# Constants loaded beside the first projection, keys turned a turn ahead, and eight quarters of projection moved from the merge to the routing

### Which function is being tuned?

```python
xn = rms_norm(h, norm_mix)
qa, ka, va, qb, kb, vb, ga, gb = split(xn @ w_in)            # w_in 1024 x 5120
# branch A: 4 heads, differential attention, T5 bias by distance (32 buckets, max 128)
p = softmax(q1 @ k1 * scale + bias) - lam * softmax(q2 @ k2 * scale + bias)
lam = exp(sum(lambda_q1 * lambda_k1)) - exp(sum(lambda_q2 * lambda_k2)) + 0.2
o_a = rms_norm(p @ va, subln_g) * (1 - lam_init)
# branch B: 8 heads, stick-breaking attention, key strictly before query
h = h + (sigmoid(ga) * (o_a @ w_pa) + sigmoid(gb) * (o_b @ w_pb)) @ w_o
# PEER: 8 heads, product keys 2 x 128, top 16 of each, top 16 of the pairs
q = rms_norm(h, norm_ffn) @ w_q
s = q @ sub_keys                                               # (8, 2, 128, 64)
idx, g = top_16_pairs(s)                                       # 128 experts of 16384 per token
h = h + sum_k g * gelu(xn . u_tab[idx]) * v_tab[idx]           # rows of 1024 floats
y = rms_norm(h, norm_final)
```

### What was edited?

Four things change.

- The constant stage is gone. ScalarE's queue issues the loads of the constants at the start of the projection stage, while x and the weights are loaded by the sync engine; the products, transposes and copies that built the constants stand between the projection units. The bias slabs are 512 columns wide instead of 1024 (`SLAB`), the lines they are cut from 640 instead of 2048 (`LINE`), each turned by one product instead of two.
- Columns qa and qb of tile 0 stay on the chip (in the room of the final gain) and are turned from there in turn 0; the final gain is loaded in turn 1.
- From tile 3 on, the keys of a tile are turned at beats 105 to 109 of the turn before, beside its routing. On ScalarE, the copies that take turned blocks (keys, queries, probabilities) are pieces of their own, mostly one beat after TensorE's transposes, and the two halves of the queries are turned two beats apart.
- In turn 0, the eight quarters at beats 62, 65, ... 83 (the merge) are gone, and the quarters from beat 85 on are 34 instead of 26. The later quarters keep their places.

```diff
-    dist_d = dram("dist_d", (HA + 1, RELW))
-    slab_d = dram("slab_d", (HA + 1, P, SEQ))
+    dist_d = dram("dist_d", (HA + 1, LINE))
+    slab_d = dram("slab_d", (HA + 1, P, SLAB))
...
-        with ExitStack() as stage:
-            def sb(name, shape, dt=F32):
-                return stage.enter_context(nc.sbuf_tensor(name, shape, dt))
-
-            hot = sb("hot", [BUCKETS + 2, RELW])
-            table = sb("table", [BUCKETS + 2, HA + 1])
-            dist = sb("dist", [HA + 1, RELW])
...
 # projection stage, GpSimd
+                    pool.memset(ident[:], 0.0).then_inc(s_zero, 1)
...
+                    pool.wait_ge(s_dcopy, 2)
+                    pool.dma_start(dist_d[:, :], dist).then_inc(s_store, 16)
+                    pool.wait_ge(s_store, 16)
+                    for j in range(NSL):
+                        load_climb(pool, j)
 # projection stage, ScalarE, ahead of root(0)
+                    act.dma_start(gain_mix[:], a["norm_mix"][0:1, :].broadcast_to([P, D])).then_inc(s_gain, 16)
+                    act.dma_start(hot, a["distance_onehot"][:, SLAB_AT:SLAB_AT + LINE]).then_inc(s_tab, 16)
+                    act.dma_start(table[0:BUCKETS, 0:HA], a["rel_bias"], allow_slow_non_contiguous=True).then_inc(s_tab, 16)
+                    act.dma_start(table[0:BUCKETS, HA:HA + 1], a["mask_rows"][0:BUCKETS, HA:HA + 1],
+                                  allow_slow_non_contiguous=True).then_inc(s_tab, 16)
+                    act.dma_start(table[BUCKETS:BUCKETS + 2, :], a["mask_rows"][BUCKETS:BUCKETS + 2, :]).then_inc(s_tab, 16)
+                    for c in range(2):
+                        act.dma_start(subk[:, :, c, :], a["peer_sub_keys"][0, :, c].rearrange("h n e -> n h e")).then_inc(s_subk, 16)
+                    for n, name in enumerate(("lambda_q1", "lambda_k1", "lambda_q2", "lambda_k2")):
+                        act.dma_start(lams[:, n, :], a[name][0:1, :].broadcast_to([P, 64])).then_inc(s_lam, 16)
+                    act.dma_start(gain_sub[:], a["subln_gain"][0:1, :].broadcast_to([P, P])).then_inc(s_gsub, 16)
                     root(0)
                     root(1)
 # projection stage, TensorE, behind product(n) and turn_x(n + 1)
-                        if n in FLIP_AT:
-                            flip_rows(FLIP_AT.index(n))
+                        if n % FIRST == FIRST - 1:
+                            if c == 0:
+                                bias_lines()
+                            if c == 1:
+                                turn_sub_keys()
+                            if 0 <= c - FLIP_AT < NSL:
+                                flip_rows(c - FLIP_AT)
 # turns
-            quarter_beats = [b for b in range(2, MERGE_AT, 2)] + [b for b in range(MERGE_AT, KEYS_AT, 3)] + [b for b in range(KEYS_AT, KEYS_AT + 26)]
+            quarter_beats = [b for b in range(2, MERGE_AT, 2)] + [b for b in range(KEYS_AT, KEYS_AT + 34)]
-            at(0, "keys")
-            at(0, "queries")
+            for g in range(2):
+                at(0, "keys", 0, g)
+                at(0, "take_keys", 0, g)
+            for g in range(2):
+                at(2 * g, "queries", g)
+                at(2 * g + 1, "take_queries", g)
...
                 at(b + 7, "turn", u, 0, 0)
+                at(b + 8, "take_turn", u, 0, 0)
                 at(b + 8, "turn", u, 0, 1)
+                at(b + 9, "take_turn", u, 0, 1)
...
+            for g in range(2):
+                at(KEYS_AT + 20 + 3 * g, "keys", 1, g)
+                at(KEYS_AT + 21 + 3 * g, "take_keys", 1, g)
+
+            def turned_now(t, ahead):
+                return FIRST <= t + ahead < NPT and (t + ahead >= TURNED_EARLY) == bool(ahead)
...
-                for n, col in enumerate((QA, QB)):
+                for n, col in enumerate((QA, QB) if t else ()):
...
-                    pe.wait_ge(s_qin, t * 32 + 32)
-                    pe_rows(pe, o_sb)
+                    if t:
+                        pe.wait_ge(s_qin, t * 32)
+                    pe_four(pe, o_sb if t else gain_fin, which[0])
...
-                        act.wait_ge(s_bq, NQ)
+                            act.wait_ge(s_bq, 4 * (1 + max(n for n in range(len(B_UNITS)) if B_UNITS[n][1] == u - 1)))
```

More of the change, by code:

```diff
@@ L39 @@
 TD = 8
-SLABW = 2 * SEQ - P
+SLAB = 512
+SLAB_AT = SEQ - SLAB
+LINE = SLAB + P
 PAGES = 2
@@ L59 @@
 KEYS_AT = 85
+TURNED_EARLY = 3
 FIRST = 2
@@ L131, in build @@
         eps_t = keep("eps_t", [P, 1])
-        one_t = keep("one_t", [P, 1])
         subkT = keep("subkT", [P, PH, 2 * P])
         half_scale = keep("half_scale", [P, 2])
-        with ExitStack() as stage:
-            def sb(name, shape, dt=F32):
-                return stage.enter_context(nc.sbuf_tensor(name, shape, dt))
-            hot = sb("hot", [BUCKETS + 2, RELW])
-            table = sb("table", [BUCKETS + 2, HA + 1])
-            dist = sb("dist", [HA + 1, RELW])
[L144 to L239, removed]
@@ L246, in build @@
         s_out = semaphore("kv_out")
-        s_gain = semaphore("t_gain")
+        s_gffn = semaphore("t_gain_ffn")
+        s_gfin = semaphore("t_gain_fin")
         s_bw = [semaphore(f"b_w{n}") for n in range(4)]
@@ L266, in xT_of @@
             if t < NPT - 1:
-                first = (FIRST + 1 + t - FIRST) * P
+                first = (t + 1) * P
                 return keyT[:, k0:k1, first:first + P]
@@ L303, in build @@
             xn = [sb("xn", [P, D])[:], val[:, NPT - 1, :]]
-            sq = val[:, FIRST, :]
-            climb, slab = (val[:, n:n + 2, :] for n in (FIRST + 1, FIRST + 3))
+            sq = val[:, 2, :]
+            slab = val[:, 3:6, :].rearrange("p a (b c) -> p (a b) c", c=SLAB)
+            hot = val[0:BUCKETS + 2, 6, 0:LINE]
+            lams = gain_ffn[:, 0:256].rearrange("p (n e) -> p n e", e=64)
+            prod = gain_ffn[:, 256:384].rearrange("p (n e) -> p n e", e=64)
+            dist = gain_ffn[0:HA + 1, 384:384 + LINE]
+            subk = keyT[:, :, FIRST * P:(FIRST + 1) * P].rearrange("p h (c e) -> p h c e", c=2)
+            table = sb("table", [BUCKETS + 2, HA + 1])
+            dots = sb("dots", [P, 2])
+            expd = sb("expd", [P, 2])
+            diff = sb("diff", [P, 1])
             flip = sb("flip", [P, P])
@@ L325, in build @@
             s_st = [semaphore(f"p_st{n}") for n in range(3)]
-            s_climb = [semaphore(f"k_climb{n}") for n in range(2)]
+            s_climb = semaphore("k_climb")
+            s_gain = semaphore("c_gain")
+            s_gsub = semaphore("c_gsub")
+            s_lam = semaphore("c_lam")
+            s_subk = semaphore("c_subk")
+            s_tab = semaphore("c_tab")
+            s_ident = semaphore("c_ident")
+            s_eps = semaphore("c_eps")
+            s_zero = semaphore("c_zero")
+            s_dot = semaphore("c_dot")
+            s_exp = semaphore("c_exp")
+            s_link = semaphore("c_link")
+            s_dist = semaphore("c_dist")
+            s_dcopy = semaphore("c_dcopy")
+            s_skT = semaphore("c_skT")
+            s_skc = semaphore("c_skc")
+            s_store = semaphore("c_store")
             s_flip = semaphore("k_flip")
@@ L329, in build @@
             s_slab = semaphore("k_slab")
-            s_slab_out = [semaphore(f"k_slab_out{n}") for n in range(2)]
+            s_slab_out = semaphore("k_slab_out")
             s_kT = semaphore("k_kT")
@@ L336, in build @@
             NU = NCH * FIRST
-            passing = [n for n in range(NU) if n // FIRST not in (2, 5)]
-            FLIP_AT = (4, 6, 8, 10, 12)
-            SLAB_OUT_AT = (6, 8, 10, 12, 14)
+            direct = [n for n in range(NU) if n // FIRST in (2, 5)]
+            asked = [n for n in range(NU) if n // FIRST in (0, 3) and n % FIRST == 0]
+            passing = [n for n in range(NU) if n not in direct and n not in asked]
+            FLIP_AT = 3
             keyed = [n for n in range(NU) if n // FIRST in (1, 4)]
@@ L349, in unit_out @@
                     return pout[:, passing.index(n) % 3, :]
+                if n in asked:
+                    return gain_fin[:, (c // 3) * CH:(c // 3 + 1) * CH]
                 return val[:, t, (c // 3) * CH:(c // 3 + 1) * CH]
@@ L396, in _ @@
                                        base=1 - P, pattern=[[1, P]], channel_multiplier=1).then_inc(s_flip, 1)
-                    load_climb(pool, 0)
-                    load_climb(pool, 1)
+                    pool.memset(subkT[:], 0.0).then_inc(s_zero, 1)
+                    pool.wait_ge(s_dcopy, 2)
[3 more added lines that the diff above has]
+                        load_climb(pool, j)
                     for n in range(NU):
                         c, t = n // FIRST, n % FIRST
-                        pool.wait_ge(s_ev, n + 1)
-                        m = pool.dma_start(projected(c, t), unit_out(n))
-                        if n in passing:
-                            m.then_inc(s_st[passing.index(n) % 3], 16)
-                        else:
-                            m.then_inc(s_out, 16)
```

(151 more changed lines are left out.)

37 lines of the change are left out of this document (22 added, 15 removed).

### What did one profiled run look like?

One profiled execution on the slowest core, in us unless ns is written; L12 is line 12 of the kernel. 1 busy time (PEld: TensorE's weight loads), 2 busy tenths in 40 slices (PEclk: granted clock), 3 DMA queues, 4 the chain that ended last, 5 costly groups with the idle time before them and its releaser, 6 DMA issues.

```text
span 3669.9 us, 28399 instructions
## 1 busy us (share of the span) xinstructions
PE 2861.0 (78%) x7680; PEld 1298.7 (35%) x7680; DVE 2670.1 (73%) x5564; ACT 931.5 (25%) x1844; POOL 2314.0 (63%) x2217
## 2 busy tenths in 40 slices
PE   6889978968788667777777777877788778777646
PEld 4644433424333323233324432433244324333211
DVE  4314687879777967897779777977797776667775
ACT  4331321112112312232223222422243213412110
POOL 0100466667667766777677767776777677667776
PEclk9999999989899889989998999999999999889978
DMA  6633799999999999999999999999999999999998
GB/s 209 235 128 126 273 416 419 412 416 397 419 406 391 396 398 400 420 380 412 403 416 372 410 417 409 380 399 418 411 361 399 408 412 391 368 378 393 395 408 355
DMA packets 407937, 1371.89 MB, mean 374 GB/s; under 512 B 47805, under 2 KB 52029, under 8 KB 406589
## 3 DMA queue, kind: packets, MB, share of 16 engines
q0 software_dynamic: 316384, 1151.48, 79.2%
q1 hardware_dynamic: 67812, 174.29, 12.7%
q10 hardware_dynamic: 23584, 44.31, 3.2%
HBM read 1340.23 MB, written 29.66 MB: 373 GB/s over the span
## 4 chain that ended last, share of the span: by engine, by line
POOL 23%; DMA 20%; PE 15%; issue 10%; DVE 8%; ACT 2%; SPq 1%; DVEq 0%; ACTq 0%; POOLq 0%
POOL t_ring L1230 23%; DMA t_ring<-in_peer_v,t_idx 12%; PE ps L1316 6%; PE ps L1476 5%; DVE t_ring L2026 3%; DMA t_ring<-in_peer_u,t_idx 2%; DVE t_acc L2047 2%; DMA t_big<-in_w_out 2%; DMA t_big<-in_peer_w_query 2%; PE ps L1460 2%; PE ps L1258 1%; DMA keyT<-in_cache_k_sb 1%; DMA keyT<-in_w_out 1%; ACT t_pTr L1503 1%; SPq L1127 1%
## 5 line engine op out<-in xcount | busy, mean ns | idle before, releaser
L1230 POOL DMA_INDIRECT t_ring<-in_peer_u,t_idx x1088 | 1129.4, 1038 | 777.4 <-issue 259.6
L1476 PE MATMUL ps<-t_ring,t_diag 128*128 128x512 f32 (+1 forms) x2472 | 1283.5, 647 | 428.0 <-DMA t_ring<-in_peer_v,t_idx 402.7
L1230 POOL DMA_INDIRECT t_ring<-in_peer_v,t_idx x1088 | 1165.2, 1071 | 399.5 <-issue 280.3
L2026 DVE CUSTOM_DVE_ANT_0 t_ring<-t_ring,ps 128x1024 f32<-128x1024 f32 x960 | 1162.9, 1214 | 342.2 <-DMA t_ring<-in_peer_u,t_idx 336.8
L1476 PEld LDWEIGHTS ps<-t_ring,t_diag 128*128 128x128 f32 (+1 forms) x2472 | 447.1, 197 | 1154.8 <-DMA t_ring<-in_peer_v,t_idx 737.1
L2047 DVE SCALAR_TENSOR_TENSOR t_acc<-t_ring,t_wgt,t_acc 128x1024 f32<-128x1024 f32 x469 | 603.2, 1286 | 119.9 <-DMA t_ring<-in_peer_v,t_idx 109.6
L1460 PE MATMUL ps<-val,keyT 128*128 128x512 f32 x800 | 392.0, 627 | 52.2 <-DMA val<-in_w_in 40.0
L1316 PE MATMUL ps<-t_big,t_pTr 128*128 128x512 f32 x732 | 364.4, 642 | 62.3 <-DMA t_big<-in_w_out 21.7
L1666 ACT ACTIVATE t_diag<-ident,t_wgt 128x128 f32<-128x128 f32 x583 | 224.2, 399 | 513.5 <-PE ps L1476 486.3
L1503 ACT COPY t_pTr<-ps 128x512 f32<-128x512 f32 (+3 forms) x216 | 110.8, 513 | 622.1 <-PE ps L1258 622.1
L1316 PEld LDWEIGHTS ps<-t_big,t_pTr 128*128 128x128 f32 x732 | 143.4, 205 | 272.0 <-issue 152.5
(11 more groups left out here) (226 smaller groups left out, 2262.7 us busy)
## 6 DMA issues: line engine op xcount, KB each, us to landing
t_big<-in_peer_w_query SPq DMA_DIRECT2D x72, 512.0 KB, 7.9
t_big<-in_w_out SPq DMA_DIRECT2D x70, 512.0 KB, 7.9
val<-in_w_in ACTq DMA_DIRECT2D x52, 512.0 KB, 9.8
wraw<-in_w_in SPq DMA_DIRECT2D x40, 512.0 KB, 5.7
t_ring<-in_peer_u,t_idx POOLq DMA_INDIRECT x1088, 7.7
t_ring<-in_peer_v,t_idx POOLq DMA_INDIRECT x1088, 7.7
t_big<-in_w_proj_sb SPq DMA_DIRECT2D x24, 512.0 KB, 9.5
proj_d<-val ACTq DMA_DIRECT2D x36, 256.0 KB, 5.9
```

The lines of the kernel that those rows point to most:

```text
L1230: pool.indirect_dma_start(row(kind, e, s), None, table, bass.IndirectOffsetOnAxis(ap=idx[:, e % 2, s:s + 1], axis=0)).then_inc(s_ring[g % ...
L1476: m = nc.tensor.matmul(ps[0:n, c, :], diag[:, v_place[e, s] % NDG, 0:n], row("v", e, s)[:, c * CH:(c + 1) * CH], start=v_first(e, s), stop ...
L2026: nc.vector.tensor_tensor_reduce(out=row("u", e, s), in0=row("u", e, s), in1=x_row, scale=1.0, scalar=0.0, op0=ALU.mult, op1=ALU.add, accu ...
```

### What were the times without the change?

| | |
|---|---|
| time, median of 3 runs | 3685.76 us (3678.83 to 3698.7) |
| profiled execution, own time | 3671.72 us |
| its span | 3669.9 us |
| TensorE busy | 2861.0 us (78%) |
| VectorE busy | 2670.1 us (73%) |
| GpSimd busy | 2314.0 us (63%) |
| ScalarE busy | 931.5 us (25%) |
| gathers of u and v rows | 1088 + 1088 |
| DMA traffic | 1371.89 MB, mean 374 GB/s, 1151.48 MB of it by the gathers' queue |

### What was predicted before the run?

DMA-bound gathers and a front of about 376 us without gathers bound the time; the change acts on the front. 13 + 2 + 3 + 0 + 4 = 22 us, 3686 to 3664 us; predicted 3663 us, 3632 to 3687.

### What happened to the run time?

Change in run time: +0.92%.

| | before | changed |
|---|---|---|
| time, median of 10 runs each | 3687.01 us (3678.83 to 3698.7) | 3719.72 us (3716.73 to 3734.27) |
| ratio | | 1.0092, interval 1.0074 to 1.0109 |
| span of the profiled execution | 3669.9 us | 3714.9 us |

The change costs 32.7 us in the medians and 45.0 us between the two profiled executions. These lines of the changed kernel answer to those of before: the timeline of the first 31 us, with the earlier trace rows,

What follows compares the result with a forecast made beforehand.

Steps and rivals of the forecast that it cites:

- The step that failed: From the first gather on, DMA engines are busy nine tenths or more, so the gathers' pace is hardly touched.
- The constants and the queries: Front: first square near 12 us, minus 13, weights waiting, minus 2; tile 0's queries skip memory, minus 3.
- The quarters: Turn 0: eight leave the merge, shortening it about 7 us, but push back turn 1's queries; counted as zero.
- The keys turned ahead: Start of five turns that DMA bounds: transposes saved there, minus 4 us.
- The way to a slower time that was named: Late quarters and later ScalarE copies delay dot products 5 us a turn, 40 us over eight turns: 3704 us; slower, 0.08.

### Why was the prediction wrong?

**The main cause.** The changed kernel is slower because the removal of the constant stage also removed an unused tile of 128 x 1, which had put the ring of gather buffers on a multiple of 256 bytes. 32 bytes lower, the DMA engines take a mean of 166.7 instead of 164.2 ns for each of some 280,000 gather packets, and they are the limit of all the turns. With 277,000 of them behind the tenth gather, that is 277,000 x 2.5 ns / 16 engines = 43 us, and the packets of the other queues took 9 us more per engine. The stretch from the tenth gather (the first that needs a buffer back) to the end grew by 57 us between the two profiled executions (3271 to 3328 us), and by some 45 us if the medians are gone by. The runs show the cause in both directions: with the tile put back, and nothing else, the changed kernel took 3669.1 instead of 3719.7 us, and that stretch 3282 us; with the tile taken from the kernel before, that kernel took 3742.6 instead of 3689.9 us. With the ring alone moved back to its old place the changed kernel took 3677.2 us; with the ring alone moved up by 32 bytes, and what lies behind it by 64, the kernel before took 3736.2 instead of 3687.9 us.

**The step that failed.** The prediction said that the gathers run at a pace that the change hardly touches. It read rightly that DMA bounds the turns (busy share 1.01 in both kernels; the DMA line of the page shows 7 and 8 tenths in the slice where the gathers start and in the last, and not nine in every one), and then looked only at when the gathers start, not at what one packet costs. That cost rose from 164.2 to 166.7 ns, and with it the pace fell. The removed tile was in the change; what it does to the addresses of the tiles behind it was not asked. Nothing in the sum or among the rivals held it.

**The constants and the queries.** Predicted: 15 us for loading the constants beside the projection, 3 us for queries that stay on the chip, together 18. ScalarE's first square of x came 8.5 us earlier (24.79 to 16.26 us) and not 13, as its own issues of the loads ended at 14.9 us and a table load stood behind them. The first product of the projection came 12.9 us earlier (43.43 to 30.55 us) where 15 had been counted. The queries' 3 us came out as sized: TensorE's idle time before the first transposes of turn 0 fell from 9.50 to 6.50 us. Yet those transposes came 25.5 us earlier and not 18. Most of the rest was made between the projection's first product and its last, where no term of the sum stood: the flips of the bias slabs, on lines of half the width, took 10 products instead of 20 there, about 6 us less of TensorE. Their lines, before and after (times of one product in ns: shortest, median, longest):

```profile
L582 PE MATMUL ps<-val,flip x20: 592/592/667, 77.6 to 140.6; 128*128 128x512 f32 x20
...
L583 PE MATMUL ps<-val,flip x10: 590/593/697, 85.8 to 134.4; 128*128 128x512 f32 x10
```

The mechanism was right, and the terms together were sized 7 us too small.

**The quarters.** Predicted: zero, as a merge shorter by 7 us would pay for a later turn 1. The merge did not shorten (76.5 us before, 77.9 us after): without the quarters TensorE idled in it, and its granted clock averaged 0.83 instead of 0.96. The later turn 1 was real: the gathers waited 23.4 us for the first dot products, 11.5 us before. With the unused tile put back, moving the eight quarters back to the merge brought the kernel from 3669.1 to 3642.8 us, of which 17.3 us stand at the tenth gather. So the term is 17 to 26 us lost, not zero. It is the second cause of the measured outcome.

**The keys turned ahead.** Predicted: 4 us saved. This stays open. With the unused tile and the eight quarters both put back, the profiled execution had its tenth gather 30.9 us before that of the original kernel, and its last gather 32.0 us before: the turns between gave 1 us. But that execution of the original kernel took 15 us less than its median. By the medians the gain is 47 us (3689.9 to 3642.8 us; an estimate from the ratio's interval is 28 to 61 us), which leaves room for some 16 us in the turns.

**What cancelled.** With the unused tile alone put back, the changed kernel took 3669.1 us, close to the predicted 3663 us. That is luck: without its two losses, the tile and the late quarters, the change would have gained some 44 to 47 us where the terms for constants, queries and keys held 22, and the late quarters, counted as zero, took 26 of them back.

**The way to a slower time that was named.** Late quarters and later copies were to cost 5 us in every turn. The late quarters do cost, but once, at the start of the gathers. With the unused tile put back the changed kernel took 3282 us from its tenth gather to its end, the original one 3271 us, so a cost of 40 us in the turns is excluded. What was foreseen at 3704 us is not what made the 3720 us.

**What stays open.** Why a packet into a shifted ring takes longer. The Trainium skill, "DMA: Bandwidth & Descriptors", section "How a descriptor splits into AXI transactions", says of what a descriptor reads that a transaction starts at a 256-byte boundary, so that a descriptor that starts off one pays for unused beats of its first transaction. Here it is the place that is written that moved; in these runs offsets of 32, 64 and 224 bytes all cost. If the page's counting held for that side too, an estimate by it for 4096 bytes is 129, 130 and 135 beats instead of 128 (0.8, 1.6 and 5.5%); the measured means of 167.2, 166.8 and 166.7 ns against 164.2 ns (1.5 to 1.8%) do not grow that way. Nor does it explain that packets of another queue into a buffer 32 bytes over a multiple of 256 went at 159 ns once the ring alone was back on its boundary. Whether a multiple of 128 bytes would do was not tried.

### What carries over to other kernels?

In a kernel that is bound by gathers, a tile that is added or removed ahead of the landing buffers is a change of their addresses: write down the first byte of the buffers that take most of the traffic and give them a start on a multiple of 256 bytes, the one place without the loss here, on purpose and not by the luck of what lies before them. When the DMA engines are as busy as before but move fewer GB/s, compare the packets' durations before any theory of order. Work that fills an engine's waits can be worth keeping there: eight quarters of some 14 us made the merge 0.7 us longer and held TensorE's clock up, and moved to a stretch where TensorE had no waits they delayed what came next by 17.3 us. Before two profiled executions are subtracted, compare each with the timed runs of its kernel.

### What did the runs show of the hardware?

- A landing buffer 32, 64 or 224 bytes over a multiple of 256 made the kernel slower by 1.2 to 1.4%: 37 to 45% of the 4096-byte gather packets took 159 ns instead of 97%, the rest mostly up to 172 ns.
- The slow packets spread to other queues: 4096-byte packets of the sync engine's loads had a median of 161 or 162 ns while the ring was shifted, and 159 ns with the ring alone back on its boundary, although their own buffers were 32 bytes over a multiple of 256 then (224 over before). Ahead of the gathers, the 2048-byte packets of ScalarE's queue, most of them projection weights loaded into shifted buffers, took a median of 86 ns in the changed kernel instead of 84 ns.
- The same merge took 77.7 us with 177 products and transposes at a mean granted clock of 0.93 and 77.0 us with 146 at 0.87 (the unused tile put back in both).
